# A-head scores as pairs of 64-row matmuls, and a new order of the work in the attention stages

## What was changed

Scores of part A: a head pair sits in partitions 0 to 63 and 64 to 127 of a tile of queries and keys. Before, each head's query was padded with zeros to 128 rows; now the padding (and its memsets on GpSimd) is gone, each head's matmul reads its own 64 rows, and the matmuls of the two heads alternate (`pair_scores`). The tie steps, which were spread over the rounds of part A on VectorE, stand ahead of and right behind the first two masks; `rank` has another place in memory and waits for an earlier transpose. The loop over rounds is written out on TensorE, ScalarE and VectorE. The turning of the B queries moves into the unit V5. Scores, masks and exps of the B heads 12 to 15 move into the first four tiles of group 0 of part B (before, the scores of 15 alone and the exps of 14 and 15 were there), and two roundings of output weights go to tiles 4 and 5.

```diff
--- before.py
+++ after.py
@@ -83,15 +83,11 @@
 HEADS = HA + HB
 GH = 4
 SM_A = 4
-LAG_T, LAG_V = 3, 4
 NPB = 4
 LAG_B = 2
 
-ROUNDS = [[i] for i in range(HA)] + [[HA, HA + 1], [HA + 2, HA + 3], [HA + 4, HA + 5], [HA + 6]]
-EARLY = 3
-
-LAST_SCORES_J = 1
-LAST_EXPS_J = (1, 3)
+
+SCORES_J = {0: 12, 1: 13, 2: 14, 3: 15}
 OUT1_J = 5
 UV_J = 2
 
@@ -237,8 +233,9 @@
         junk = at("junk", [P, WIDTH], BF16, UT + 4 * K)
         qraw = at("qraw", [P, WIDTH], F32, UT + 6 * K)
         kb = at("kb", [P, T, 2, HD], F32, UT + 10 * K)
-        qahi = at("qahi", [P, HA // 2, 2, P], F32R, UT + 8 * K)
-        qalo = at("qalo", [P, HA // 2, 2, P], F32R, UT + 12 * K)
+        qahi = at("qahi", [P, HA // 2, P], F32R, UT + 8 * K)
+        qalo = at("qalo", [P, HA // 2, P], F32R, UT + 10 * K)
+        rank = at("rank", [P, SEQ], F32, UT + 12 * K)
         olat = at("olat", [P, WIDTH], F32, UT + 12 * K)
 
 
@@ -248,7 +245,6 @@
         ka = at("ka", [P, TA, WIDTH], F32, G)
         va = at("va", [P, TA, WIDTH + HD], F32, G + 12 * K)
         qbst = at("qbst", [P, HB, P], F32R, G)
-        rank = at("rank", [P, SEQ], F32, G + 4 * K)
         oa = at("oa", [P, WIDTH], F32, G + 4 * K)
         ob = at("ob", [P, WIDTH], F32, G + 6 * K)
         h = at("h", [P, D], F32, G + 8 * K)
...
@@ -507,10 +503,6 @@
             lows(C_QA)
             rope_key(4)
             rope_key(5)
-
-            pool.wait_ge(s_tr, USE_AT[("kbT", 1)] + 1)
-            for q in (qahi, qalo):
-                g.memset(q[:, :, :, :].bitcast(F32), 0.0).then_inc(s_pad, 1)
 
             def rope_query(name, count):
                 pool.wait_ge(s_pev, UNIT_AT[name, 0])
@@ -687,11 +679,7 @@
             highs(C_QB, 0, 4)
             evac("V", 2)
 
-            def q_high(lanes, e):
-                return qahi[lanes, :, e, :], tbank(("qa",), lanes).rearrange("p (n q) -> p n q", q=P)
-
-            act.wait_ge(s_pad, 2)
-            part_high(("qa",), q_high(slice(0, HD), 0), q_high(slice(HD, P), 1))
+            part_high(("qa",), (qahi[:, :, :].rearrange("p n q -> p (n q)"), tbank(("qa",))))
             highs(C_QB, 4)
             evac("V", 3)
             evac("QB", 0)
@@ -721,10 +709,10 @@
             exps(0)
             exps(1)
             key_high(3)
-            evac("V", 5)
             for n in range(2):
                 part_high(("qb", n), (qbst[0:HD, 4 * n:4 * n + 4, :].rearrange("p h q -> p (h q)"),
                                       tbank(("qb", n), slice(0, HD))))
+            evac("V", 5)
 
             def p_copy(head):
                 if head >= 2:
@@ -732,16 +720,30 @@
                 bank_copy(("P", head, 0), pt[:, head % 2, 0:512], tbank(("P", head, 0)))
 
             out0 = STREAM.index(C_OUT0) * STEPS
+            p_copy(0)
+            p_copy(1)
             exps(2)
-            for r in range(EARLY, len(ROUNDS)):
-                if LAG_T <= r < HA + LAG_T:
-                    p_copy(r - LAG_T)
-                for i in ROUNDS[r]:
-                    if i < HEADS - len(LAST_EXPS_J):
-                        exps(i)
-                for n in (0, 1) if r == EARLY else (r - EARLY + 1,):
-                    if n < STEPS:
-                        w_high(out0 + n)
+            exps(3)
+            p_copy(2)
+            exps(4)
+            w_high(out0)
+            p_copy(3)
+            exps(5)
+            w_high(out0 + 1)
+            p_copy(4)
+            exps(6)
+            p_copy(5)
+            exps(7)
+            w_high(out0 + 2)
+            p_copy(6)
+            exps(8)
+            w_high(out0 + 3)
+            p_copy(7)
+            exps(9)
+            w_high(out0 + 4)
+            exps(10)
+            w_high(out0 + 5)
+            exps(11)
 
             def y_squares(b, src):
                 a.activation(junk[:, :], src, ACT.Square, accum_out=ms_y[:, b:b + 1]).then_inc(s_yss, 1)
@@ -769,8 +771,10 @@
                 pb_high(0, j)
                 if j == YA_J:
                     y_high(("ya",), 0, 4)
-                if j in LAST_EXPS_J:
-                    exps(HEADS - len(LAST_EXPS_J) + LAST_EXPS_J.index(j))
+                if j in SCORES_J:
+                    exps(SCORES_J[j])
+                if j in (4, 5):
+                    w_high(out0 + 2 + j)
                 if OUT1_J <= j:
                     w_high(out1 + j - OUT1_J)
             act.wait_ge(s_on, 2)
@@ -975,27 +979,32 @@
             unit("V", 4, {KT // 2: lambda: key_turn(1)})
             key_turn(2)
 
+            def pair_scores(p):
+
+                if p == 0:
+                    pe.wait_ge(s_fv, freed(USE_AT[("qa",)])[1])
+                else:
+                    pe.wait_ge(s_mk, 2 * p)
+                pe.wait_ge(s_keylow, 2 * (p + 1))
+                lanes = (slice(0, HD), slice(HD, P))
+                for cols in (slice(0, 512), slice(512, NKA)):
+                    for n, (q, k) in enumerate(((qahi, khi), (qahi, klo), (qalo, khi))):
+                        for e in range(2):
+                            ins = te.matmul(score_banks(2 * p + e)[:, cols], q[lanes[e], p, :], k[lanes[e], p, cols],
+                                            start=n == 0, stop=n == 2)
+                            if n == 2 and cols.stop == NKA:
+                                ins.then_inc(s_sc, 1)
+
             def scores(i):
-                if i >= 2:
-                    pe.wait_ge(s_mk, i - 1)
+                pe.wait_ge(s_mk, i - 1)
                 dst = score_banks(i)
-                if i < HA:
-                    p, e = divmod(i, 2)
-                    if i == 0:
-                        pe.wait_ge(s_fv, freed(USE_AT[("qa",)])[1])
-                    if e == 0:
-                        pe.wait_ge(s_keylow, 2 * (p + 1))
-                    for cols in (slice(0, 512), slice(512, NKA)):
-                        ins = three(dst[:, cols], qahi[:, p, e, :], qalo[:, p, e, :], khi[:, p, cols], klo[:, p, cols],
-                                    True, True)
-                else:
-                    head = i - HA
-                    if head % GH == 0:
-                        pe.wait_ge(s_fv, freed(USE_AT[("qb", head // GH)])[1])
-                    for cols in (slice(0, 512), slice(512, SEQ)):
-
-                        te.matmul(dst[:, cols], qbst[:, head, :], kbhi[:, cols], start=True, stop=False)
-                        ins = te.matmul(dst[:, cols], qbst[:, head, :], kblo[:, cols], start=False, stop=True)
+                head = i - HA
+                if head % GH == 0:
+                    pe.wait_ge(s_fv, freed(USE_AT[("qb", head // GH)])[1])
+                for cols in (slice(0, 512), slice(512, SEQ)):
+
+                    te.matmul(dst[:, cols], qbst[:, head, :], kbhi[:, cols], start=True, stop=False)
+                    ins = te.matmul(dst[:, cols], qbst[:, head, :], kblo[:, cols], start=False, stop=True)
                 ins.then_inc(s_sc, 1)
 
             def p_turn(head):
@@ -1019,22 +1028,36 @@
                                     va[:, j, head * HD:head * HD + P], start=(j == 0), stop=(j == TA - 1))
                 ins.then_inc(s_pv, 1)
 
-            scores(0)
-            scores(1)
-            unit("V", 5, {KT // 2: lambda: key_turn(3)})
-            scores(2)
-            pe.wait_ge(s_rq, 2)
-            for n in range(2):
-                turn(("qb", n), [qraw[:, (4 * n + j) * HD:(4 * n + j + 1) * HD] for j in range(4)])
-            for r in range(EARLY, len(ROUNDS)):
-                for i in ROUNDS[r][:1]:
-                    scores(i)
-                if LAG_T <= r < HA + LAG_T:
-                    p_turn(r - LAG_T)
-                if r >= LAG_V:
-                    values(r - LAG_V)
-                for i in ROUNDS[r][1:]:
-                    scores(i)
+            def query_turns():
+                pe.wait_ge(s_rq, 2)
+                for n in range(2):
+                    turn(("qb", n), [qraw[:, (4 * n + j) * HD:(4 * n + j + 1) * HD] for j in range(4)])
+
+            pair_scores(0)
+            unit("V", 5, {3: lambda: key_turn(3), 7: query_turns})
+            p_turn(0)
+            pair_scores(1)
+            p_turn(1)
+            values(0)
+            pair_scores(2)
+            p_turn(2)
+            values(1)
+            p_turn(3)
+            values(2)
+            pair_scores(3)
+            p_turn(4)
+            values(3)
+            p_turn(5)
+            values(4)
+            scores(8)
+            p_turn(6)
+            values(5)
+            scores(9)
+            p_turn(7)
+            values(6)
+            scores(10)
+            values(7)
+            scores(11)
 
             def slot_tile(head, j):
 
@@ -1084,8 +1107,8 @@
 
             for j in range(T):
                 pb_turn(0, j)
-                if j == LAST_SCORES_J:
-                    scores(HEADS - 1)
+                if j in SCORES_J:
+                    scores(SCORES_J[j])
                 if j >= LAG_B:
                     pb_values(0, j - LAG_B)
                 if j == YA_J:
@@ -1307,9 +1330,8 @@
```

(50 more changed lines are left out.)

## The program it belongs to

```python
u = rmsnorm(h, norm_in_gain)
qa, ka, va, za, qb, ckv, zb, iq, ik, iw = split_columns(u @ w_in)
o_a = dilated_mixture(rope(qa), rope(ka), va)        # A: 8 heads of 64, windows (128,1), (512,4), (2048,16)
y_a = rmsnorm(o_a * silu(za), branch_norm_gain_a)
ckv = rmsnorm(ckv, kv_norm_gain)                     # B: shared latent of 128
kb = rope(ckv @ w_uk)                                # one key of 64 for 8 heads
# indexer: sum_h iw[t,h] * relu(iq[t,h] . ik[s]), the 256 best causal keys of each query
o_lat = indexed_sparse_attention(rope(qb), kb, ckv, rope(iq), rope(rmsnorm(ik)), iw * const)
o_b = einsum('bshc,hcd->bshd', o_lat, w_uv)
y_b = rmsnorm(o_b * silu(zb), branch_norm_gain_b)
out = rmsnorm(h + concat(y_a, y_b) @ w_out, final_norm_gain)
```

## Where the time went without the edit

| | |
|---|---|
| time, median of 2 runs | 219.81 us |
| the profiled execution: its time, and the span of its slowest core (5) | 221.02 us, 219.2 us |
| spans of the eight cores | 215.8 to 219.2 us |
| busy share: TensorE, VectorE, ScalarE, GpSimd | 91%, 76%, 62%, 54% |
| TensorE busy in 150 to 155, 155 to 160, 160 to 165 us | 5.00, 4.87, 5.00 us |
| VectorE busy in the same | 4.97, 4.93, 4.93 us |
| TensorE busy in 175 to 180, 180 to 185, 190 to 195 us | 4.79, 3.93, 3.93 us |
| granted TensorE clock from 130 to 200 us | 1.00 |
| tie step 0 (L1339, L1340), step 1 (L1342), step 2 (L1345) | 1.28 and 0.15, 0.75, 2.28 us |
| tie step 5 (L1351) | 0.71 us |
| mask of an A head, of a B head (L1364, 128x768 and 128x1024), each | 958 ns, 1220 ns |
| the two splits of the turned B queries on VectorE (L1141) | 147.80 to 149.08 us |
| first transpose of exps of B (L823) | 175.86 us |

### Profiler output for the unedited kernel

How to read it: one execution, slowest core, us unless ns; L and a number is a source line. 1 busy time by engine, 2 the same in 40 slices (tenths; PEclk the granted TensorE clock), 3 DMA queues, 4 the chain that set the end, 5 groups by cost and what they waited for, 6 DMA issues and landing times. The chain is left out here.

```text
span 219.2 us, 3364 instructions; the slowest of 8 cores (215.8 to 219.2 us)
## 1 busy us (share of the span) xinstructions
PE 198.7 (91%) x1122; PEld 172.1 (79%) x1122; DVE 166.3 (76%) x374; ACT 135.6 (62%) x280; POOL 117.4 (54%) x138
## 2 busy tenths in 40 slices
PE   0499999999799999999999999999999998899980
PEld 0489999999578998958877888888898876688760
DVE  4479998485068999999999999729998795844442
ACT  2589998086457693645554434957776887845232
POOL 2224440448933987999999958333661302772011
PEclk9999888999969999999999999999999999999999
DMA  4998996622850264494640650000641110510002
GB/s 74 264 302 272 265 278 204 159 81 62 135 189 0 56 187 147 105 290 129 208 154 10 201 175 1 4 0 0 194 136 56 49 46 3 141 51 0 4 0 96
DMA packets 13681, 25.91 MB, mean 118 GB/s; under 512 B 2272, under 2 KB 3424, under 8 KB 13664
## 3 DMA queue, kind: packets, MB, share of 16 engines
q1 hardware_dynamic: 13664, 25.70, 41.6%
HBM read 25.17 MB, written 0.52 MB: 117 GB/s over the span
## 5 line engine op out<-in xcount | busy, mean ns | idle before, releaser
L427 POOL TENSOR_TENSOR wlo<-wraw,whi 128x512 fp32r<-128x512 f32 x56 | 73.4, 1339 | 34.5 <-ACT whi L554 32.7
L828 PE MATMUL psum<-whi,uhi 128*128 128x512 f32 (+1 forms) x128 | 50.8, 397 | 0.8 <-POOL wlo L427 0.8
L829 PE MATMUL psum<-wlo,uhi 128*128 128x512 f32 (+1 forms) x128 | 49.4, 386 | 0.0
L830 PE MATMUL psum<-whi,ulo 128*128 128x512 f32 (+1 forms) x128 | 49.4, 386 | 0.0
L554 ACT ACTIVATE whi<-wraw 128x512 fp32r<-128x512 f32 (+1 forms) x62 | 36.2, 619 | 13.0 <-DMA wraw<-wrest 13.0
L1299 DVE TENSOR_SCALAR_CACHE_REDUCE hits<-score,cand 128x1024 uint8<-128x1024 f32 x31 | 39.4, 1270 | 0.0
L828 PEld LDWEIGHTS psum<-whi,uhi 128*128 128x128 f32 x128 | 24.5, 192 | 6.1 <-POOL wlo L427 2.4
L830 PEld LDWEIGHTS psum<-whi,ulo 128*128 128x128 f32 x128 | 24.5, 191 | 4.2
L829 PEld LDWEIGHTS psum<-wlo,uhi 128*128 128x128 f32 x128 | 24.5, 192 | 3.6
L469 POOL TENSOR_TENSOR flo<-fraw,fhi 128x516 fp32r<-128x516 f32 x8 | 10.5, 1312 | 20.2 <-ACT fhi L591 20.2
L1141 DVE TENSOR_TENSOR plo<-psum,phi 128x512 fp32r<-128x512 f32 x16 | 10.9, 690 | 8.7 <-PE psum L830 7.5
(11 more groups left out here) (234 smaller groups left out, 461.2 us busy)
## 6 DMA issues: line engine op xcount, KB each, us to landing
wraw<-wrest SPq DMA_DIRECT2D x56, 256.0 KB, 3.2
xraw<-xt SPq DMA_DIRECT2D x7, 512.0 KB, 7.9
fraw<-wfirst SPq DMA_DIRECT2D x8, 258.0 KB, 6.3
wraw<-wkeys SPq DMA_DIRECT2D x6, 224.0 KB, 7.8
xraw<-xt SPq DMA_DIRECT2D x2, 256.0 KB, 5.1
caus<-caus SPq DMA_DIRECT2D x1, 512.0 KB, 5.1
h<-xrows SPq DMA_DIRECT2D x1, 512.0 KB, 4.7
fgain<-fgain SPq DMA_DIRECT2D x1, 512.0 KB, 5.2
```

The costliest lines, as they stand in the source:

```text
L427: g.tensor_tensor(split_of(c, 1)[:, k, 0:CHUNK_W[c]], raw, hi, ALU.subtract).then_inc(s_wlo, 1)
L828: te.matmul(dst, xh, wh, start=first, stop=False, **kw)
L829: te.matmul(dst, xh, wl, start=False, stop=False, **kw)
L830: return te.matmul(dst, xl, wh, start=False, stop=last, **kw)
```

## On the chip

Slower: a run takes 6.6% more time than it did.

The changed kernel takes 234.16 us (median of 11 runs, 232.37 to 235.88) against 219.46 us before (median of 10 runs): ratio 1.0657, 95% interval 1.061 to 1.0703. It is 14.7 us slower. The ratio is taken from the executions of each kernel in which no die ran at a lower clock than the other, so it is not quite the quotient of the two medians. The profiled execution took 233.55 us, with spans of 227.8 to 231.4 us on the eight cores.

A forecast was written before the change was run, and what follows sets the result against it. TensorE was taken as the bound from 150 to 177 us, VectorE almost as full. Pair savings and two waits left part B's start unchanged; 2.8 us more work, partly absorbed by 0.8 us waits, gave 2.2 us slower: 222.0 us, range 219.3 to 224.6.

The forecast's parts named there:

- 2.8 us more work: Part B's transposes start at 175.9 us as before, but with four score heads left, not one; 0.8 us of waits absorb part.
- 2.5 us for the turned B queries: Ahead of part A's first exps transposes: TensorE, ready near 147.5 us, stands 2.5 us until the B queries come about 150.
- 2.6 us for the exps of head 11: Ahead of the B transposes: head 11's scores are the last work before them; mask, exps and read idle TensorE 2.6 us.
- The start of part B: Following the new order, the B transposes start at 175.9 us, as before, with four score heads left instead of one.
- What the pairs save: Part A scores on TensorE: two 64-row matmuls at once save 0.8 us a pair, 3.1 us in all.
- little gain in the short half: The 256-key matmuls of a pair of A heads fall only to about 0.6 us; the 512-key half falls to 0.7.

## Review

### Why the prediction was wrong

The forecast was 222.0 us, with a range of 219.3 to 224.6 us; it came to 234.16 us.

**The main cause.** The scores, masks and exps of four B heads were moved into the first four tiles of part B's group 0. There the in-order queues of ScalarE and VectorE close a ring: rounding of a tile (ScalarE), its remainder, then the new head's mask (VectorE), that head's exps (ScalarE), and only behind them the next rounding. It turns once in 3.62 us, while TensorE needs about 2.1 us for such a tile. Group 0 took 23.4 us where it had taken 11.3. With that move alone made in the kernel before, group 0 took 21.9 us and the kernel was 4.65% slower; with that move alone taken out of the changed kernel, it took 12.8 us and the ratio fell from 1.066 to 1.030; and with every score left in its tile and only ScalarE's exps put one tile later, it took 14.6 us (15.7 to 16.1 on four cores with a lower clock), ratio 1.043.

**The step that failed.** The prediction said of the four heads: "That is 2.8 us more work, of which waits of some 0.8 us there absorb a part." It priced the move as TensorE work, by TensorE's rate, because TensorE was full in the page before. The dependence between the other two engines was not followed. It could have been, from durations of before: rounding 0.60, remainder 0.69, mask 1.22, exps 1.15 and its read 0.19 us make 3.85 us a tile end to end, above TensorE's 2.1; in the changed kernel the starts lie 0.61, 0.61, 1.25 and 1.15 us apart, which is 3.62. The sum also had a small gap: 2.8 us of work less 0.8 us is 2.0, and the forecast took 2.2, with no term for the rest. Neither engine looks busy in such a ring (VectorE 10.75 us and ScalarE 12.64 us of 23.96 in group 0), so no busy share warns of it.

**The clock.** The prediction had no term for it. The granted clock was 1.00 from 130 to 215 us in the kernel before; after the change it fell behind the waits, on the slowest core to 0.82 (145 to 150 us), 0.66 (175 to 180) and 0.50 (190 to 195, which is its lower level, 1.2 of 2.4 GHz), and work that came then went slower. Matmuls that nobody needs, put into group 0's waits, held it at 1.00 there and brought group 0 from 23.4 to 20.7 us; the ratio was 1.060 (1.051 to 1.068) against 1.066 (1.061 to 1.070), which is not a difference that can be told from noise. So in group 0 the lower clock is 2.7 us and the ring 9.4 us. On the one core of that run whose clock never fell, part A took 40.9 us, 1.9 more than the 39.05 of before, and on the other seven 41.5 to 44.3 us.

**TensorE's waits ahead of the transposes of parts A and B.** Foretold: 2.5 us for the turned B queries, which VectorE splits only behind the tie steps, and 2.6 us for the exps of head 11. Measured: 2.75 and 2.60 us; right. Not foretold: 2.8 us for the last key pair (the keys of the last two A heads). Its copy stands behind the exps of heads 0 and 1 on ScalarE, whose masks now stand behind three tie steps on VectorE. With that copy put ahead of the exps, and tie steps 4 to 6 behind the splits, on top of the move undone, the ratio went from 1.030 to 1.011 and part A from 42.4 to 40.0 us. This is the second cause. The two edits were made together, and what each is worth was not tried; of the two waits, that for the key pair vanished, and that for the B queries stayed at 2.2 us. In the last 1.1% the trace shows two things, which no run took apart: group 0 is 1.5 us longer than before, because TensorE reaches it earlier ahead of VectorE, and part A took 40.0 to 40.5 us on the five cores whose clock fell behind the remaining wait, but 38.4 to 38.9 us on the three whose clock stayed at 1.00.

**The start of part B.** The prediction had it come at the same time as before, with fewer heads done. Measured from the end of VectorE's search for the 256th best score it came 2.9 us later (41.96 against 39.05 us). The wait that was not foretold and the lower clock lie in that stretch. The three heads fewer are worth little there: with the move alone in the kernel before, part A was 0.9 us shorter (38.2), not the 2.8 us that the heads' scores take on TensorE.

**What the pairs save.** Foretold: 0.8 us a pair, 3.1 in all (four times 0.8 is 3.2), if two 64-row matmuls run at once, with little gain in the short half. In the trace both halves run at once, and one head's values take 1.26 us of TensorE in the kernel before (160.74 to 162.00 us) and one head's scores 1.13 us (152.38 to 153.51). After, values start at 157.17, the pair at 158.61 and the transposes behind it at 159.85: 1.42 us for the pair, the 0.18 us in front of it included, where two heads took 2.26: 0.84 us a pair. The size was right by luck, by two errors that cancel: the short half does gain, and 0.18 us is lost as TensorE goes over to 64 rows. The Trainium skill (TensorE: Matmul & The Clock Gate, "Why this matters for your kernels") says that matmuls in different row groups run concurrently; the trace agrees, with two starts in 0.23 us. The Trainium skill (TensorEngine Tiling (Array Packing), "Key Properties") says that a change of the tiling mode drains TensorE; the 0.18 us between the last values matmul and the first of a pair, which stands in no round before, fits that. But the saving was worth nothing in time: with the pairs alone in the kernel before the ratio was 0.9986 (0.9955 to 1.0017). On the core of the profile page VectorE was full from 145 to 160 us (4.93 to 4.96 us of each 5), and what TensorE no longer did it waited. The clock was not the reason: it fell on one core of eight, and part A took 38.9 us on all of them.

### What to carry to other kernels

Before work of several engines is moved into a loop, write down one turn of it as a ring through the queues, each engine's program order included, and add up its durations: if that sum exceeds the fullest engine's share, the ring sets the time and no busy share shows it. Order can open it without less work: what waits for another engine goes one turn later in its queue (here 14.6 in place of 23.4 us). And when an engine at 100% is relieved beside another at 99%, ask first what the second would give; here 3.4 us less TensorE work bought nothing that could be measured.

### What the runs showed of the hardware that was not expected

The waits ahead of part A cost more than their length, and not the same on every core. With the B scores back in part A and two queue orders changed, three cores kept a granted clock of 1.00 and took 38.4 to 38.9 us for part A, and five fell to 0.68 to 0.81 in a window of 5 us and took 40.0 to 40.5 us, though all do the same. With the B scores back alone, all eight fell, and the length went with where they fell: five cores had their lowest window in 140 to 145 us, with TensorE busy for 3.1 us of it, and took 42.4 us; the other three had it in 145 to 150 us, with TensorE busy for 4.1 to 5.0 us, and took 43.9 us. In the kernel before, where the clock did not fall, the spread is 0.8 us. As the time is that of the slowest core, the unlucky one counts.

VectorE's operations behind the search are also not of fixed length. Making `eq` from `score` took 0.75 us before and 1.87 us in the changed kernel, the scan 2.28 and 2.71 us; both overlap GpSimd's key remainders, from 134.25 to 136.69 us. Tie step 5 (`score` from `score`) took 0.71 us before and 1.66 us in the changed kernel, within GpSimd's last key remainders (142.86 to 145.50 us). With the two queue orders changed, the scan took 3.27 us within GpSimd's stretch of 134.06 to 140.55 us, where its four remainders took 6.49 us instead of twice 1.98:

```profile
134.06 6.49 POOL L519 TENSOR_TENSOR klo<-kraw,khi 128x512 fp32r<-128x512 f32 x4 [1.61 <-ACT kraw L562]
```

```profile
134.80 3.27 DVE L1373 TENSOR_TENSOR_SCAN rank<-eq 128x1024 f32<-128x1024 bf16 x1
```

Overlap alone does not decide it: in the same kernel `eq` took its 0.75 us from 134.01 us on, beside the same stretch of GpSimd. That the one engine slows the other was not tried.
